# Second expert layer: the low part of a half-filled row block beside its high part in one stationary tile

### Which function is being tuned?

```python
def clamped_swiglu(hcat):
    glu, lin = hcat[..., :D_EXPERT], hcat[..., D_EXPERT:]
    glu = jnp.minimum(glu, SWIGLU_LIMIT)
    lin = jnp.clip(lin, -SWIGLU_LIMIT, SWIGLU_LIMIT)
    return glu * jax.nn.sigmoid(SWIGLU_ALPHA * glu) * (lin + 1.0)
...
top_val, top_idx = lax.top_k(logits, TOP_K)          # 4 of 32 experts for each token
top_w = jax.nn.softmax(top_val, axis=-1)
...
    def expert_block(args):
        xb, e = args
        act = clamped_swiglu(xb @ w1[e] + b1[e])     # w1[e]: 1024 x 2048
        return act @ w2[e] + b2[e]                   # w2[e]: 1024 x 1024
...
ys = ys * row_w[:, None]
out = segment_sum(ys, row_tok)                       # added up by token
```

### What was edited?

Jobs of 129 to 192 rows have at most 64 rows in their second half. For these, VectorE writes the low part of the second half's activations into rows 64 to 127 of its high tile, which then holds both parts. The matmul of that tile with the high weights so gives the high product in the lower 64 partitions of the bank and the low product in the upper 64, and the 16 separate low matmuls of the second half are left out. At the end of the job ScalarE copies the upper 64 partitions of the two banks to the lower ones of a buffer, VectorE adds the lower 64 of the banks, and scales the sum into the output rows. Jobs over 192 rows do as before; expert 0, whose job is built first, counts as at least 193 rows. In every job the order of the second layer's matmuls within a piece is by part now, and the choice is made by branches at run time.

```diff
+MID = 192
...
-            chain.step(nc.vector.tensor_scalar(code[:, 0:1], code[:, 0:1], float(P + 1), None, ALU.max))
+            chain.step(nc.vector.tensor_scalar(code[:, 0:1], code[:, 0:1], float(MID + 1), None, ALU.max))
...
+    low_sums, low_added = at(g, EG, D)[0:P // 2], Since(g.row_made, 3)
...
@@ TensorE, second layer @@
-                        for h in range(halves):
-                            rows = slice(h * P, (h + 1) * P)
+                        def second(h, x, y):
                             for a in range(2):
                                 f = 2 * (q % 4) + a
-                                for x, y in ((act_hi, 0), (act_hi, 1), (act_lo, 0)):
-                                    last = nc.tensor.matmul(bank(g, 2 * c + h), x[:, f, rows], second_part(q, wide)[:, y, a, :],
-                                                            start=(f == 0 and x is act_hi and y == 0), stop=(f == FT - 1 and x is act_lo))
+                                last = nc.tensor.matmul(bank(g, 2 * c + h), x[:, f, h * P:(h + 1) * P], second_part(q, wide)[:, y, a, :],
+                                                        start=(f == 0 and x is act_hi and y == 0), stop=(f == FT - 1 and x is act_hi and y == 1))
+                            return last
+
+                        for h in range(halves):
+                            second(h, act_hi, 0)
+                            if h == 0:
+                                second(h, act_lo, 0)
+                            else:
+                                with pe.If(count > MID):
+                                    second(h, act_lo, 0)
+                            last = second(h, act_hi, 1)
...
@@ ScalarE, end of a job (whole() is the loop of before) @@
+                with act.If(count > MID):
+                    whole(2)
+                with act.Else():
+                    act.wait_ge(y_made, 4 * n + 2)
+                    nc.scalar.activation(low_sums[:, 0:HALF], bank(g, 1)[P // 2:P], ACT.Copy)
+                    whole(1)
+                    act.wait_ge(y_made, 4 * n + 4)
+                    nc.scalar.activation(low_sums[:, HALF:], bank(g, 3)[P // 2:P], ACT.Copy).then_inc(yg_act, 1)
...
@@ VectorE, low part of the activations @@
+                    if wide:
+                        with dve.If(count > MID):
+                            low_act(act_lo[:, fs, 0:JOB], slice(0, JOB)).then_inc(act_lo_ready, 1)
+                        with dve.Else():
+                            low_act(act_lo[:, fs, 0:P], slice(0, P))
+                            low_act(act_hi[:, fs, MID:JOB], slice(P, MID)).then_inc(act_lo_ready, 1)
...
@@ VectorE, end of a job @@
+                if wide:
+                    with dve.If(count > MID):
+                        whole(2)
+                        dve.sem_inc(low_added.sem, 2)
+                    with dve.Else():
+                        whole(1)
+                        dve.wait_ge(yg_act, 2 * n + 4)
+                        upper = slice(0, P // 2)
+                        for c in range(2):
+                            last = nc.vector.tensor_tensor(low_sums[:, c * HALF:(c + 1) * HALF], low_sums[:, c * HALF:(c + 1) * HALF],
+                                                           bank(g, 1 + 2 * c)[upper], ALU.add)
+                        last.then_inc(low_added.sem, 1)
+                        dve.wait_ge(low_added.sem, 2 * n + (low_added.count + 1))
+                        nc.vector.tensor_scalar(yg[upper, 1, :], low_sums, weight(n, 1)[upper], None, ALU.mult).then_inc(yg_dve, 1)
+                        dve.wait_ge(yg_dve, 2 * n + 4)
+                        dve.sem_inc(low_added.sem, 1)
...
                 if wide:
                     with dve.If(next_count > P):
                         for p in range(3):
                             first_low(n + 1, p)
```

More of the change, by code:

```diff
@@ L2019, in first_wide, with job @@
                 last.then_inc(made, 1)
-            def job(n, wide, next_count):
+            def job(n, wide, count, next_count):
                 pe.wait_ge(xt_dve, 2 * n + 2)
@@ L2072, in _ @@
                     with pe.If(count > P):
-                        job(n, True, next_count)
+                        job(n, True, count, next_count)
                     with pe.Else():
-                        job(n, False, next_count)
+                        job(n, False, count, next_count)
                 with pe.Else():
@@ L2167, in job, with whole @@
                         act.nop()
[L2168 to L2171, removed]
+                def whole(halves):
+                    act.wait_ge(yg_free, n + 1)
+                    for h in range(halves):
+                        act.wait_ge(y_made, 4 * n + (3 + h if wide else 4))
+                        nc.scalar.activation(yg[:, h, HALF:], bank(g, 2 + h), ACT.Copy, scale=weight(n, h)).then_inc(yg_act, 1 if wide else 2)
+                if not wide:
+                    whole(1)
+                    return
+                with act.If(count > MID):
[6 more added lines that the diff above has]
+                    nc.scalar.activation(low_sums[:, HALF:], bank(g, 3)[P // 2:P], ACT.Copy).then_inc(yg_act, 1)
             act.sem_inc(yg_act, 2)
@@ L2220, in first_low, with job @@
                 nc.vector.tensor_tensor(first_part[p][:, 1], first_of(p), first_part[p][:, 0], ALU.subtract).then_inc(v_lo_ready.sem, 1)
-            def job(n, wide, next_count, expert):
+            def job(n, wide, count, next_count, expert):
                 def split(i):
@@ L2250, in job, with low_act @@
                         split(4 * c + 7)
-                    dve.wait_ge(act_hi_ready, 4 * n + c + 1)
-                    nc.vector.tensor_tensor(act_lo[:, 2 * c:2 * c + 2, 0:w], act_t[:, 2 * c:2 * c + 2, 0:w], act_hi[:, 2 * c:2 * c + 2, 0:w],
-                                            ALU.subtract).then_inc(act_lo_ready, 1)
+                    fs = slice(2 * c, 2 * c + 2)
+                    def low_act(out, cols):
+                        dve.wait_ge(act_hi_ready, 4 * n + c + 1)
+                        return nc.vector.tensor_tensor(out, act_t[:, fs, cols], act_hi[:, fs, cols], ALU.subtract)
+                    if wide:
[4 more added lines that the diff above has]
+                            low_act(act_hi[:, fs, MID:JOB], slice(P, MID)).then_inc(act_lo_ready, 1)
+                    else:
+                        low_act(act_lo[:, fs, 0:P], slice(0, P)).then_inc(act_lo_ready, 1)
                     if not wide and c < 3:
@@ L2265, in job, with whole @@
                     low(n, q, wide)
[L2266 to L2269, removed]
+                def whole(halves):
+                    dve.wait_ge(yg_free, n + 1)
+                    for h in range(halves):
+                        dve.wait_ge(y_made, 4 * n + (1 + h if wide else 2))
+                        nc.vector.tensor_scalar(yg[:, h, 0:HALF], bank(g, h), weight(n, h), None, ALU.mult).then_inc(yg_dve, 1 if wide else 2)
+                if wide:
[3 more added lines that the diff above has]
+                    with dve.Else():
+                        whole(1)
+                        dve.wait_ge(yg_act, 2 * n + 4)
[8 more added lines that the diff above has]
+                        dve.sem_inc(low_added.sem, 1)
+                else:
+                    whole(1)
+                    dve.sem_inc(low_added.sem, 2)
                 if wide:
@@ L2287, in _ @@
                     with dve.If(count > P):
-                        job(n, True, next_count, expert)
+                        job(n, True, count, next_count, expert)
                     with dve.Else():
-                        job(n, False, next_count, expert)
+                        job(n, False, count, next_count, expert)
                 with dve.Else():
```

### What did one profiled run look like?

The page is one execution under the profiler, slowest core; times in us unless marked ns, Lnnn a source line. Parts: engine busy times, 40 slices in busy tenths (PEclk is TensorE's granted clock), DMA queues, the critical chain, the costliest instruction groups (busy, mean ns, idle before and its releaser), DMA issues.

```text
span 2882.6 us, 46220 instructions
## 1 busy us (share of the span) xinstructions
PE 2717.2 (94%) x16516; PEld 2244.1 (78%) x16517; DVE 1504.1 (52%) x2611; ACT 1056.0 (37%) x1670; POOL 298.7 (10%) x318
## 2 busy tenths in 40 slices
PE   7899989979999997999999999999999999999995
PEld 3366655656666454899999999999899999999994
DVE  5555436763111146666666666665455444544444
ACT  2144324542110121545555555553233333333333
POOL 1000000000000123001111111110111111111111
PEclk9999989989999995999999999999999999999997
DMA  4000010011111535666666666667999999999994
GB/s 139 1 9 5 15 31 15 1 35 33 44 44 44 188 52 184 209 204 204 205 210 210 205 215 216 217 204 234 309 342 338 342 343 346 335 340 343 342 343 165
DMA packets 423534, 523.14 MB, mean 181 GB/s; under 512 B 27716, under 2 KB 334408, under 8 KB 423432
## 3 DMA queue, kind: packets, MB, share of 16 engines
q1 hardware_dynamic: 403544, 464.31, 49.8%
q0 software_dynamic: 18880, 57.91, 8.4%
q10 hardware_dynamic: 1040, 0.00, 0.0%
HBM read 482.23 MB, written 39.95 MB: 181 GB/s over the span
## 4 chain that ended last, share of the span: by engine, by line
PE 59%; DMA 1%; issue 1%; ACT 0%; DVE 0%; SPq 0%; POOLq 0%; POOL 0%; ACTq 0%
PE banks L2005 21%; PE banks L2015 19%; PE banks L2056 17%; PE banks L1997 1%; DMA arena<-acc_rows 0%; DMA acc_rows<-arena,rows 0%; SPq L1937 0%; ACT parts L2100 0%; DVE arena L2299 0%; DVE parts L2220 0%; ACT arena L2192 0%; ACT parts L2127 0%; ACT arena L2171 0%; POOLq L1963 0%; POOL acc_rows L1957 0%
## 5 line engine op out<-in xcount | busy, mean ns | idle before, releaser
L2005 PEld LDWEIGHTS banks<-arena 128*128 128x128 f32 x5376 | 604.8, 192 | 8.5 <-issue 6.9
L2005 PE MATMUL banks<-arena 128*128 128x128 f32 x5376 | 605.1, 275 | 6.5 <-issue 6.5
L2015 PE MATMUL banks<-parts 128*128 128x256 f32 x4608 | 558.0, 284 | 7.3 <-issue 4.2
L2015 PEld LDWEIGHTS banks<-parts 128*128 128x128 f32 x4608 | 557.4, 193 | 8.9 <-issue 4.6
L2056 PE MATMUL banks<-parts 128*128 128x512 f32 x2160 | 498.3, 391 | 0.0
L2056 PEld LDWEIGHTS banks<-parts 128*128 128x128 f32 x2160 | 403.0, 188 | 82.1
L2216 DVE TENSOR_TENSOR parts<-arena,parts 128x1024 fp32r<-128x1024 f32 x264 | 315.3, 1223 | 128.4 <-ACT parts L2120 128.4
L2239 DVE TENSOR_SCALAR arena<-banks,arena 128x128 f32<-128x128 f32 (+1 forms) x528 | 181.5, 393 | 335.5 <-PE banks L2005 335.5
L2220 DVE TENSOR_TENSOR parts<-arena,parts 128x1024 fp32r<-128x1024 f32 x192 | 233.9, 1224 | 197.0 <-ACT parts L2127 195.9
L2120 ACT ACTIVATE parts<-arena 128x1024 fp32r<-128x1024 f32 x264 | 269.7, 1054 | 88.3 <-PE banks L2056 44.8
L2127 ACT ACTIVATE parts<-arena 128x1024 fp32r<-128x1024 f32 x192 | 201.2, 1054 | 177.9 <-PE banks L2015 123.1
(11 more groups left out here) (306 smaller groups left out, 2754.4 us busy)
## 6 DMA issues: line engine op xcount, KB each, us to landing
arena<-in_w SPq DMA_DIRECT2D x264, 1024.0 KB, 7.6
arena<-in_w SPq DMA_DIRECT2D x66, 2048.0 KB, 12.7
arena<-in_w_in SPq DMA_DIRECT2D x27, 512.0 KB, 5.2
arena<-in_x SPq DMA_DIRECT2D x16, 512.0 KB, 8.1
h_rows<-arena POOLq DMA_DIRECT2D x10, 512.0 KB, 7.6
acc_rows<-arena SPq DMA_DIRECT2D x8, 512.0 KB, 5.6
arena<-acc_rows SPq DMA_DIRECT2D x8, 512.0 KB, 8.1
out<-arena SPq DMA_DIRECT2D x8, 512.0 KB, 5.2
```

Source lines behind the costliest of these rows:

```text
L2005: last = nc.tensor.matmul(bank(g, 2 * (c % 2) + s)[:, a * JOB:a * JOB + P], w1[c][:, s, k, a * P:(a + 1) * P], xt[:, k, 0:P], start=(k == ...
L2015: last = nc.tensor.matmul(bank(g, 2 * (c % 2) + s)[:, a * JOB:(a + 1) * JOB], first_part[p][:, y, k, :], x[:, k, :], start=(k == 0 and y = ...
```

### What were the times without the change?

| | |
|---|---|
| median of 3 runs | 2884.49 us (2879.27 to 2884.92) |
| profiled execution, time | 2884.05 us |
| its span | 2882.6 us |
| PE busy | 2717.2 us, 94% of the span |
| PEld (weight load, beside PE) busy | 2244.1 us, 78% |
| DVE (VectorE) busy | 1504.1 us, 52% |
| ACT (ScalarE) busy | 1056.0 us, 37% |
| POOL (GpSimd) busy | 298.7 us, 10% |
| chain that ended last, PE banks L2005, L2015, L2056 | 21%, 19%, 17% of the span |

### What was expected?

TensorE was taken to bound the expert stage. Five middle jobs losing 1.2 us each and the last gaining 3.7 made +2.3 us on the time before, so 2886 us, range 2875 to 2898.

### Did it help?

The kernel needs nearly the same time, 0.47% more.

The kernel after takes 2896.25 us (median of 6 runs, 2894.48 to 2897.57) against 2883.02 us before (6 runs): ratio 1.0047, 95% interval 1.0036 to 1.0058, so slower by about 13 us. The profiled execution has a span of 2895.5 us, before 2882.6.

What follows compares the result with a forecast made beforehand.

Steps and rivals of the forecast that it cites:

- the wait: At a middle job's end, TensorE waits for VectorE's first low part of the next job: about 4.9 us.
- the sum: Over all middle jobs: 5 x 1.2 - 3.7 = +2.3 us, nearly nothing.
- the likeliest case: Whole kernel: time after the change within 0.2% of before, chance 0.53.
- the scaling: VectorE scaling 1024 columns at a middle job's end, some 1.2 us, from 0.69 for 512.
- The number of middle jobs: Jobs of 129 to 192 rows among the 12 wide ones: 6 taken, 4 to 8 possible.
- the matmuls' worth: Second layer of each middle job: 16 matmuls removed from TensorE's path, 16 x 0.229 = 3.7 us.
- the hand-overs between the steps: Passing between copy, adds, scaling and low part at a middle job's end, included in the about 4.9 us.
- The job before the narrow ones keeps its gain: Last middle job, followed by a narrow one: keeps its 3.7 us, as the first piece needs no low part.
- TensorE's branches hide: New branches in wide jobs should hide in TensorE's queue, as the job loop's do.
- A middle job followed by a wide one loses 4.9 - 3.7 = 1.2 us: At such a job's end: wait of about 4.9 us against 3.7 saved, five times in the forecast.
- The rival way to be slower: Eight new branches a wide job don't hide, 0.1 us each: 10 us, for 2896 us; slower had chance 0.27.

### Why was the prediction right about the wait and 10 us short in the sum?

The forecast was 2886 us, within 0.2% of before; measured were 2896.25 us against 2883.02, a ratio of 1.0047. The time lies inside the stated range, but the likeliest case, within 0.2%, was wrong.

**The main cause.** VectorE's program puts the end of a middle job, one of 129 to 192 rows (wait for ScalarE's last copy, two adds, the scaling) before the low parts of the next job's first weight pieces. TensorE therefore idles for 4.58 us at the end of five of the six middle jobs, and its granted clock then falls to half, which makes the next first layer 1.5 to 2.8 us longer. Together that is 22.9 us of idle time and 9.4 us of slow matmuls, more than the 21.7 us that the removed matmuls give back. With the low parts moved ahead of the adds, and all else of the change kept, the kernel took 2864.37 us against 2880.84 before, with no idle time at these places.

**What was right.** The number of middle jobs, 6, and the matmuls' worth, 3.7 us a job (22.02 - 18.40 = 3.62 in the trace). The wait: about 4.9 us were forecast, 4.58 measured. That it came out so near is in part luck, for the scaling was put at 1.2 us and took 0.75, while the hand-overs between the steps, put at about 0.2 us, took about 0.5. It counts from the last matmul: with the 16 matmuls put back it was still 4.44 us. The job before the narrow ones keeps its gain: the first narrow job starts without a wait. TensorE's branches hide: the last job over 192 rows, which has them too, takes 69.60 us (1505.19 to 1574.79), as before (1504.96 to 1574.56).

**The step that failed.** "A middle job followed by a wide one loses 4.9 - 3.7 = 1.2 us" sets the wait against the 16 matmuls that a middle job saves, and counts an idle TensorE at the length of its wait. It left out what the idle time does to the clock behind it. The five first layers took 47.82, 47.75, 49.01, 48.22 and 47.77 us, together 9.4 us more than 5 x 46.23. With 18 unused matmuls in each of the five waits, the clock stayed at 1.00, these first layers took 46.34 us, and the kernel took 2885.36 us, 1.0011 of before (interval 1.0002 to 1.0021): with the missing term taken away, near the forecast, which was within 0.1% of before.

**The sum with the measured terms.** -6 x 3.62 + 22.9 (idle time, five times) + 9.4 (clock) = +10.6 us. The trace has the narrow stage start 2002.84 - 1991.29 = 11.55 us later, 0.23 of it from before the middle jobs; the other 0.7 is the overlap of a job's last matmul with the next job's first, which each wait takes away too (about 0.15 us). Another 0.35 us come up to the start of the second narrow job, where from is not shown, and 1.15 us in its first layer (31.38 and 30.23). It stands behind an idle time of 6.5 us that both kernels have, and over its first 5 us the granted clock was 0.50 after the change and 0.71 before. That makes the 13 us.

**The rival way to be slower** that was named, branches that don't hide, gave 2896 us, and the time came out there, but not for that reason: the price was right by chance. The range held by luck too, since the clock's 9.4 us were in no term of the forecast.

**What the profile before would have shown.** Its second wide job started after an idle time of 4.18 us and took 47.83 us where the next took 46.24, with the granted clock at 0.66 over its first 5 us. Five times 1.6 us from that row would have made the forecast about 8 us longer.

### What carries over to other kernels?

Work that is moved off a busy engine lands in another engine's program, and in an engine that runs in order its place can matter more than its amount: put what the critical engine needs next ahead of what has to wait. A wait on TensorE can cost more than its length: here 4.58 us of idle time made the matmuls behind it 1.5 to 2.8 us longer, and 0.50 us only 0.1. Look in the profile for an earlier idle time of about that length, and read the price from the instructions that follow it. Here the kernel lost 13 us with the adds in one place and gained 16.5 us with the same adds in another.

### What did the runs show of the hardware?

The same idle time didn't cost the same each time. After 4.58 us of it, one first layer had the granted clock at 0.50 for 2.2 us and at 0.74 for the next 2, and took 47.75 us; another had it at 0.50 for 4.9 us and took 49.01 us. Behind the first of the five the clock was still 0.93 for half a microsecond and fell to 0.50 then, with TensorE busy again. Behind an idle time of 0.50 us the clock stayed at 1.00.

VectorE scaled 64x1024 elements (partitions by columns) from SBUF in 0.75 us, no longer than 128x512 from PSUM (0.75 us); 1.2 us had been assumed from the number of columns. Source and partitions differ at once, so which of them makes it as fast no run here shows.
